# Prompt and sample tokens in separate products: one 512-column product per weight tile, and a packed fp32 product for the 32 sample tokens ahead of a slab's first k tile

## The chip, the cores and the metric

The kernel runs on one core of a Trainium2 chip. A core has five engines that run side by side, each through its own list of instructions in order, and meet only at semaphores: TensorE (PE in the profile; its weight loads are a row of their own, PEld), VectorE (DVE), ScalarE (ACT), GpSimd (POOL), and SyncE (SP), which here only issues transfers. Activations and weights lie in SBUF; TensorE writes its products to PSUM, eight banks of 512 float32 numbers in each of 128 partitions. The metric is the time of one execution in microseconds.

## The reference, cut to what matters

One inference step of two decoder layers, in float32. 512 prompt tokens and 8 x 4 sample tokens share all weights, so the kernel carries both as one block of T = 544 tokens.

```
def conv_ffn(x, hist, norm_g, w_up, conv_w, w_down):
    gate, val = jnp.split(rmsnorm(x, norm_g) @ w_up, 2, axis=-1)
    gconv, new_hist = causal_dwconv(gate, hist, conv_w)
    return (jax.nn.silu(gconv) * val) @ w_down, new_hist
layer 0:  x += [short conv | forgetting attention](rmsnorm(x) @ w_in0) @ w_out0;   x += conv_ffn(x)
layer 1:  x += conformer_conv(x)  (w_pw1, 31-tap conv, LayerNorm, w_pw2);         x += conv_ffn(x)
```

d_model is 1024, d_ff 2816. The products with the weight matrices are what the change is about; attention, convolutions and norms stay as they are.

## The kernel before

Activations lie transposed, channels on partitions and tokens along the row. A **slab** is 128 output channels of one product: it needs one load of a weight strip (`w_raw`, 8, 6 or 5 tiles of 128x128, 512 KB or less), and two passes over it. ScalarE copies it to fp32r, which rounds (`w_h`, line 791), and GpSimd subtracts that from the raw weights (`w_l`, line 664). The activations are split in the same way: `xa_h` and `xa_l` behind a norm, `h_h` and `h_l` for a hidden layer. A product is then w_h x_h + w_h x_l + w_l x_h, three fp32r products that give about float32 accuracy. `slab` (L1768) issues them on TensorE, and since a PSUM bank holds 512 numbers, each as two halves of 272 tokens: 6 matmuls for a weight tile (a "k tile"), 48 in a slab of 8 tiles.

There are 196 such slabs, in phases that `plan` lists: qkv 12, out 8, up00 24, down00 16, up01 20, down01 16, pw1 16, pw2 8, then up10, down10, up11, down11 as in the first feed-forward block. Slabs of down*0 have 6 tiles and of down*1 have 5, and two of them add into one result; all others have 8. The projections for the mixer's gates run inside the attention in a form of their own (L2019), which the change leaves alone.

What sets the order: four slots of weights, so the loads and the two splits run three slabs ahead. `load` on SyncE waits until GpSimd has split the slab that had the slot (semaphore `lo`). On ScalarE `ahead` makes the high half of slab s+3 while TensorE is at slab s, and waits for that slab's load and for the end of slab s-1. In an up phase even slabs are gate channels and odd ones value channels: VectorE scales the gate, runs its 3-tap convolution (to L1585), ScalarE takes the silu (L1022), GpSimd multiplies by the inverse norm (L738), VectorE multiplies with the value product (L1590), ScalarE and VectorE split the result (L1026, L1592). Results alternate between two pairs of PSUM banks.

In pw1, two slabs make a channel chunk c: VectorE makes `u` (L1655, L1657), and then u has to be copied, shifted by 0 to 3 rows, to `u_sh` for a convolution on TensorE (`pe_conv`, L2182 and L2185: packed products of 32 output rows each, four side by side). These are 16 small transfers for a chunk from SyncE (L591; for the first and last chunk 8 from SyncE and 8 from ScalarE, L1068). TensorE runs the convolution of chunk c behind the slabs of chunk c+1. SyncE's list is written out by hand: the shifts of chunk c come behind the load of slab 2c+8.

## Time and profile before

| | us |
|---|---|
| median of 3 runs (lowest, highest) | 1512.69 (1512.01, 1517.98) |
| the profiled execution's own time | 1527.78 |
| its span, first to last instruction | 1525.9 |
| TensorE busy | 1440.1 (94%) |
| GpSimd, VectorE, ScalarE busy | 587.1, 744.6, 473.0 |
| granted TensorE clock, mean | 0.971 of full |

The profile is of one execution, the runs are others. Busy times of different engines overlap. A matmul's recorded duration includes the time until its last result is out, so consecutive ones overlap; the time that a stream of matmuls takes is read from the distance between their starts. In the timeline view neighbours of one kind are merged: "x2" is two instructions, and the duration is that of the merged piece.

### The profile page before, as it was taken

What the parts mean: (1) busy time and instruction counts of PE and PEld (TensorE: products, weight loads), DVE (VectorE), ACT (ScalarE), POOL (GpSimd) and SP (SyncE); (2) the same over time, 40 slices, a digit from 0 to 9 for tenths busy, and PEclk for the clock granted to TensorE, in tenths of its full rate; (3) what the DMA queues carried; (4) which work ended last, traced back from release to release, by engine and by line L of the source; (5) the groups of instructions that cost most, each with busy time, mean ns of one, the idle gap of its engine ahead of it and who ended that gap; (6) DMA issues with size and microseconds to landing.
All of it is one profiled execution on the core that took longest, in us unless ns stands there. A gap on an engine that the chain in (4) does not pass through costs nothing. (4 is left out here: it accounts for less than half of the span.)

```text
span 1525.9 us, 34946 instructions
## 1 busy us (share of the span) xinstructions
PE 1440.1 (94%) x13997; PEld 1326.6 (87%) x13997; DVE 744.6 (49%) x1258; ACT 473.0 (31%) x678; POOL 587.1 (38%) x321
## 2 busy tenths in 40 slices
PE   6998898899799999999999999986999999999998
PEld 5896666666689999999999987864999999999998
DVE  5654766677443544203443369988345441044411
ACT  5374222222134222312223331116443322222221
POOL 3312222222232645445444344430435444445441
PEclk9999988999989999999999999997999999999999
DMA  5416777987732332233322446560313323323222
GB/s 177 125 52 217 244 250 256 316 281 232 237 100 69 100 93 69 84 97 96 89 70 61 131 124 158 145 159 15 109 56 92 93 70 94 107 79 91 62 78 73
DMA packets 246375, 192.56 MB, mean 126 GB/s; under 512 B 12129, under 2 KB 205106, under 8 KB 246186
## 3 DMA queue, kind: packets, MB, share of 16 engines
q1 hardware_dynamic: 244753, 188.71, 40.6%
q10 hardware_dynamic: 1373, 1.84, 0.5%
q8 instruction: 77, 1.26, 0.3%
q0 software_dynamic: 144, 0.52, 0.1%
q14 instruction: 28, 0.23, 0.0%
HBM read 173.03 MB, written 6.04 MB: 117 GB/s over the span
## 5 line engine op out<-in xcount | busy, mean ns | idle before, releaser
L664 POOL TENSOR_TENSOR w_l<-w_raw,w_h 128x1024 fp32r<-128x1024 f32 (+2 forms) x195 | 432.9, 2222 | 447.6 <-ACT w_h L791 418.8
L1768 PE MATMUL banks<-xa_h,w_h 128*128 128x272 f32 x1856 | 388.2, 290 | 4.5 <-DVE tmp L1590 3.3
L1768 PE MATMUL banks<-xa_h,w_l 128*128 128x272 f32 x1856 | 384.9, 289 | 0.0
L1768 PE MATMUL banks<-xa_l,w_h 128*128 128x272 f32 x1856 | 383.6, 288 | 0.0
L1768 PEld LDWEIGHTS banks<-xa_h,w_h 128*128 128x128 f32 x1856 | 293.3, 189 | 6.8 <-issue 5.5
L1768 PEld LDWEIGHTS banks<-xa_l,w_h 128*128 128x128 f32 x1856 | 292.6, 189 | 0.0
L1768 PEld LDWEIGHTS banks<-xa_h,w_l 128*128 128x128 f32 x1856 | 290.5, 189 | 0.0
L791 ACT ACTIVATE w_h<-w_raw 128x1024 fp32r<-128x1024 f32 (+2 forms) x193 | 185.1, 961 | 182.5 <-PE banks L1768 182.2
L1768 PE MATMUL banks<-h_h,w_h 128*128 128x272 f32 x960 | 202.4, 292 | 8.1 <-DVE h_l L1737 8.0
L1768 PE MATMUL banks<-h_h,w_l 128*128 128x272 f32 x960 | 200.7, 291 | 0.0
L1768 PE MATMUL banks<-h_l,w_h 128*128 128x272 f32 x960 | 200.2, 290 | 0.0
L1529 DVE TENSOR_TENSOR x<-banks,x 128x544 f32 (+1 forms) x48 | 34.8, 725 | 271.5 <-PE banks L1768 271.5
L1768 PEld LDWEIGHTS banks<-h_h,w_h 128*128 128x128 f32 x960 | 153.2, 191 | 10.0 <-issue 7.5
L1768 PEld LDWEIGHTS banks<-h_l,w_h 128*128 128x128 f32 x960 | 153.2, 191 | 0.0
L1768 PEld LDWEIGHTS banks<-h_h,w_l 128*128 128x128 f32 x960 | 152.0, 191 | 0.0
L738 POOL TENSOR_TENSOR sr<-sl,r_all 128x544 f32<-128x544 f32 x44 | 59.8, 1360 | 232.8 <-ACT sl L1022 232.8
L1022 ACT ACTIVATE sl<-cv 128x544 f32<-128x544 f32 x44 | 29.0, 659 | 276.8 <-DVE cv L1585 276.7
L685 POOL TENSOR_SCALAR sb<-sb,small 128x128 f32<-128x128 f32 (+3 forms) x32 | 34.7, 1083 | 180.0 <-DVE small L1336 180.0
L1152 DVE TENSOR_TENSOR gate<-banks,r_all 128x544 f32<-128x544 f32 x44 | 31.8, 724 | 110.5 <-PE banks L1768 104.7
L1590 DVE TENSOR_TENSOR tmp<-banks,sr 128x544 f32<-128x544 f32 x44 | 31.9, 725 | 107.5 <-POOL sr L738 107.5
L1262 DVE STREAM_TRANSPOSE k_grp<-k_grp 128x2048 f32<-128x2048 f32 x32 | 73.5, 2298 | 0.4 <-DMA k_grp<-in_cache_k 0.4
L1576 DVE SCALAR_TENSOR_TENSOR cv<-gate,params,cv 128x511 f32<-128x511 f32 x88 | 66.1, 751 | 12.7
(286 smaller groups left out, 1698.4 us busy)
## 6 DMA issues: line engine op xcount, KB each, us to landing
w_raw<-in_w_up SPq DMA_DIRECT2D x88, 512.0 KB, 3.6
k_grp<-in_cache_k SPq DMA_DIRECT2D x128, 256.0 KB, 4.1
v_pg<-in_cache_v SPq DMA_DIRECT2D x128, 256.0 KB, 5.2
w_raw<-in_w_in SPq DMA_DIRECT2D x24, 512.0 KB, 6.5
w_raw<-in_w_down SPq DMA_DIRECT2D x32, 384.0 KB, 3.1
w_raw<-in_w_pw SPq DMA_DIRECT2D x24, 512.0 KB, 4.1
w_raw<-in_w_down SPq DMA_DIRECT2D x32, 320.0 KB, 3.1
w_raw<-in_w_out SPq DMA_DIRECT2D x8, 512.0 KB, 6.3
```

The lines of the kernel that those rows point to most:

```text
L664: g.tensor_tensor(w_l[:, slot, 0:n], w_raw[:, slot, 0:n], w_h[:, slot, 0:n].bitcast(F32), ALU.subtract).then_inc(s_lo, 1)
L685: g.tensor_scalar(sb[:, k % 2, 0:n], sb[:, k % 2, 0:n], rinv[:, w:w + 1], None, ALU.mult).then_inc(s_pn, 1)
L738: g.tensor_tensor(sr[:, j // 2, :], sl[:, j // 2, :], r_all[:, :], ALU.mult)\
L791: A(w_h[:, slot, 0:n], w_raw[:, slot, 0:n], ACT.Copy).then_inc(s_hi, 1)
L1022: A(sl[:, b, :], cv[:, b, :], ACT.Silu).then_inc(s_sl, 1)
L1152: V.tensor_tensor(halves(dst), gview(b), halves(r_all[:, :]), ALU.mult).then_inc(s_free, 1)
L1262: V.transpose(k_grp[slot][:, at, :].rearrange("p g x -> p (g x)"), k_grp[slot][:, at, :].rearrange("p g x -> p (g x)")).then_inc(s_tk, 1)
L1529: V.tensor_tensor(halves(flat(x[:, ds(m, 1), :])), gview(q % 2), halves(flat(x[:, ds(m, 1), :])), ALU.add).then_inc(s_xnew, 1)
L1576: V.scalar_tensor_tensor(yp, gate[:, b, 0:TP - n], w, yp, ALU.mult, ALU.add)\
L1590: V.tensor_tensor(halves(tmp[:, b, :]), gview(1), halves(sr[:, b, :]), ALU.mult).then_inc(s_free, 1)
L1768: ins = mm(out[:, half, 0:HT], w, v[:, half * HT:(half + 1) * HT], start=first and t == 0 and n == 0, stop=last and t == phase.tiles - 1 a ...
```

## The change

Each product is split by tokens. The 512 prompt tokens are one matmul of 512 columns, which fills one bank, in place of two of 272. The 32 sample tokens are computed apart in plain fp32, from the raw weights, with the roles swapped: the tokens (128 channels x 32) are the stationary operand and the weight tile moves, 128 columns. `sample_part` packs four k tiles side by side, each into its own 32 partitions of PSUM, and a slab's tiles go round by round. ScalarE copies the 128x128 block with the four partial sums to SBUF (`tokens_read`), and `sample_turned` multiplies it by a constant 128x32 matrix (`four_q`, `four_f`), which adds up the four parts and turns the result back to channels by tokens, in the second bank right behind the 512 columns. So a slab's 544 columns are contiguous, and VectorE reads them as before, behind one more semaphore (`slab_done`).

The packed product stands ahead of a slab's first k tile, and the turn ahead of its last one. In the first slab of a phase (both of the first two where two slabs make a result) it comes behind the slab instead, and the turn in the slab that follows.

ScalarE makes a float32 copy of the sample columns (`xa_s`, `h_s`) beside the high half, and both halves are made for 512 tokens alone. Since TensorE now reads `w_raw`, a load waits for the packed product of the slab that had the slot (`sample_part`) instead of its low split. The silu moves behind the split of the odd slab. In pw1 the shifts of chunk c move on SyncE from behind the load of slab 2c+8 to ahead of that of slab 2c+6.

```diff
-                    hi, lo = moving(k)
+                    if t == 2 and isinstance(i, int) and i == 0 and j == phase.per_group and phase.name != "qkv":
+                        sample_turned(phase, 0, 0)
+                    if t == 0 and not late:
+                        sample_part(phase, i, j, moving)
+                    if t == phase.tiles - 1 and last and not late:
+                        if phase.name == "qkv" and i == 0 and j == 1:
+                            sample_turned(phase, 0, 0)
+                        sample_turned(phase, i, j)
+                    hi, lo, _ = moving(k)
                     wh, wl = w_h[:, j, t * P:(t + 1) * P], w_l[:, j, t * P:(t + 1) * P]
                     for n, (w, v) in enumerate(((wh, hi), (wh, lo), (wl, hi))):
-                        for half in range(2):
-                            ins = mm(out[:, half, 0:HT], w, v[:, half * HT:(half + 1) * HT],
-                                     start=first and t == 0 and n == 0,
-                                     stop=last and t == phase.tiles - 1 and n == 2)
+                        ins = mm(out, w, v[:, 0:TP], start=first and t == 0 and n == 0,
+                                 stop=last and t == phase.tiles - 1 and n == 2)
                 ins.then_inc(s_slab, 1)
+                if late:
...
+                    sample_part(phase, i, j, moving)
...
+            def sample_part(phase, i, j, moving):
+
+                q, first, last = (j // phase.per_group) % 2, j % phase.per_group == 0, j % phase.per_group == phase.per_group - 1
+                for t in range(phase.tiles):
+                    k, at = t + (0 if first else phase.tiles), 32 * (t % 4)
+                    xs = xs_in[:, k, :] if phase.name == "qkv" else moving(k)[2]
+                    ins = mm(by_token(q)[at:at + 32, :], xs, w_raw[:, j, t * P:(t + 1) * P],
+                             start=first and t < 4, stop=last and t >= phase.tiles - 4)
+                ins.then_inc(s_part, 1)
+
+            def sample_turned(phase, i, j):
+
+                q = (j // phase.per_group) % 2
+                pe.wait_ge(s_tok, phase.sums(i, j) + 1)
+                mm(wide_bank[q][:, TP:T], tok_of(phase)[:, q, :], (four_q if phase.name == "qkv" else four_f)[:, :],
+                   start=True, stop=True).then_inc(s_turn, 1)
...
+            def tokens_read(phase, i, j):
+
+                q, n = (j // phase.per_group) % 2, phase.sums(i, j)
+                act.wait_ge(s_part, phase.part(i, j) + 1)
+                if not (isinstance(n, int) and n < 2):
+                    act.wait_ge(s_turn, n - 1)
+                A(tok_of(phase)[:, q, :], by_token(q), ACT.Copy).then_inc(s_tok, 1)
...
                 for j in range(4):
                     ahead(split_high, ph["pw1"], i, j, last)
+                    tokens_read(ph["pw1"], i, j)
                     if j % 2:
...
+                if 6 <= s < 22 and s % 2 == 0:
+                    shifted(s // 2 - 3)
                 if s < 16:
                     load(ph["pw1"], i, j, cols(a["w_pw1"][0], i * (2 * P) + ((j % 2) * D + (j // 2) * P)))
                 else:
                     load(ph["pw2"], i, j, cols(a["w_pw2"][0], i * 512 + j * P))
-                if s >= 8 and s % 2 == 0:
-                    shifted(s // 2 - 4)
```

On TensorE, at the seam between two slabs of up11 (layer 1's second up product), before: the last tile's matmuls, two halves each, and straight on to the next slab.

```order
L1768 MATMUL banks<-xa_l,w_h 128x272 x2
L1768 MATMUL banks<-xa_h,w_l 128x272 x2
L1756 REGISTER_ALU
L1780 REGISTER_ALU [waits lo]
L1768 MATMUL banks<-xa_h,w_h 128x272 [waits free]
L1768 MATMUL banks<-xa_h,w_h 128x272
```

The same seam now. L1830 is the turn, L1822 the packed product (rows "128x512" are the prompt tokens):

```order
L1830 MATMUL banks<-four_f,tok_f 128x32 [waits sample_copied]
L1857 MATMUL banks<-xa_h,w_h 128x512
L1857 MATMUL banks<-xa_l,w_h 128x512
L1857 MATMUL banks<-xa_h,w_l 128x512
L1837 REGISTER_ALU
L1874 REGISTER_ALU [waits lo]
L1822 MATMUL banks<-w_raw,xa_s 32x128 [waits free]
L1822 MATMUL banks<-w_raw,xa_s 32x128 x7
L1857 MATMUL banks<-xa_h,w_h 128x512
```

Half as many large matmuls, nine small ones added, and a wait for ScalarE's copy inside the slab.

On SyncE in pw1, before: nine loads of weights (slabs 0 to 8), the shifts of chunk 0, then two loads, and the shifts of chunk 1.

```order
L414 DMA w_raw<-in_w_pw 128x8x128 [waits lo] x9
L591 DMA u_sh_140<-u 32x784 [waits conv_cleared,u]
L591 DMA u_sh_140<-u 32x784 x3
L591 DMA u_sh_140<-u 32x783 x4
L414 DMA w_raw<-in_w_pw 128x8x128 [waits lo] x2
L591 DMA u_sh_141<-u 32x784 [waits u]
```

And now:

```order
L441 DMA w_raw<-in_w_pw 128x8x128 [waits sample_part] x6
L621 DMA u_sh_147<-u 32x784 [waits conv_cleared,u]
L621 DMA u_sh_147<-u 32x784 x3
L621 DMA u_sh_147<-u 32x783 x4
L441 DMA w_raw<-in_w_pw 128x8x128 [waits sample_part] x2
L621 DMA u_sh_148<-u 32x784 [waits u]
```

The loads of slabs 6, 7 and 8 have moved from ahead of the first shifts to behind them, and so on for every chunk.

On ScalarE in pw1's loop, the odd slab before: high split of the weights three slabs ahead, then the sigmoid.

```order
L790 ISA [waits raw0]
L791 ACTIVATE w_h<-w_raw 128x1024 [waits slab]
L1076 ISA
L1078 ISA [waits constants,free]
L1078 ACTIVATE sg<-sg,params 128x544
```

Now the copy for the turn stands between them, and with it behind the wait for that load (`raw0`):

```order
L820 ISA [waits raw0]
L821 ACTIVATE w_h<-w_raw 128x1024 [waits slab]
L839 REGISTER_ALU
L841 REGISTER_ALU [waits sample_part]
L842 ACTIVATE tok_f<-banks 128x128 [waits sample_turned]
L1127 REGISTER_ALU
L1129 ISA [waits constants,free]
L1129 ACTIVATE sg<-sg,params 128x544
```

So the copy of slab s waits for the weights of slab s+3.

## Rows read from the trace of the kernel before

**Rows 1.** The page: busy us of the engines, share of the span, instructions

```profile
PE 1440.1 (94%) x13997; PEld 1326.6 (87%) x13997; DVE 744.6 (49%) x1258; ACT 473.0 (31%) x678; POOL 587.1 (38%) x321
```

**Rows 2.** Busy time by stage (up01, then pw1): stretch, its length, busy us (instructions), clock

```profile
695.00:815.00 120.00, 120.00 (x960) 120.00 (x959) 52.66 (x109) 30.66 (x39) 58.45 (x29) 1.00 0.27 78
883.00:1018.00 135.00, 128.87 (x1401) 109.54 (x1399) 116.45 (x138) 30.22 (x44) 58.57 (x25) 1.00 0.57 146
```

**Rows 3.** Timeline, TensorE in up01: start, us, engine, line, operation, shapes

```profile
700.14 0.41 PE L1768 MATMUL banks<-xa_h,w_h 128*128 128x272 f32 x2
...
702.65 0.41 PE L1768 MATMUL banks<-xa_l,w_h 128*128 128x272 f32 x2
```

**Rows 4.** The same, gate projections of 288 and 256 columns, fp32r

```profile
299.78 0.30 PE L2019 MATMUL banks<-xa_h,w_h 128*128 128x288 f32 x1
...
301.79 0.30 PE L2019 MATMUL banks<-xa_h,w_h 128*128 128x288 f32 x1
...
282.47 0.28 PE L2019 MATMUL banks<-xa_l,w_h 128*128 128x256 f32 x1
...
284.01 0.28 PE L2019 MATMUL banks<-xa_h,w_l 128*128 128x256 f32 x1
```

**Rows 5.** The same, plain fp32 products of 512 columns

```profile
53.68 1.02 PE L1853 MATMUL banks<-suf,ones 128*128 128x512 f32 x2
54.54 1.02 PE L1852 MATMUL banks<-lf_k,later 128*128 128x512 f32 x2
```

**Rows 6.** The same, packed fp32 products: 32 of 128 columns in the attention

```profile
303.12 1.06 PE L1952 MATMUL banks<-v_pg,pr 128*8 128x128 f32 x32
```

**Rows 7.** The same, packed convolution in pw1, steps of 508 and 504 columns and 32

```profile
912.01 0.24 PE L2185 MATMUL banks<-u_sh,w_sh 128*32 128x32 f32 x5
...
912.93 0.24 PE L2185 MATMUL banks<-u_sh,w_sh 128*32 128x32 f32 x5
```

**Rows 8.** The same, from a slab to the packed convolution and back to a slab

```profile
964.03 0.41 PE L1768 MATMUL banks<-xa_h,w_l 128*128 128x272 f32 x2
964.37 0.16 PEld L2182 LDWEIGHTS banks<-u_sh,w_sh 128*32 128x32 f32 x8
...
968.89 0.47 PE L2185 MATMUL banks<-u_sh,w_sh 128*32 128x32 f32 x30
...
969.28 0.30 PEld L1768 LDWEIGHTS banks<-xa_h,w_h 128*128 128x128 f32 x2
...
969.52 0.32 PEld L1768 LDWEIGHTS banks<-xa_l,w_h 128*128 128x128 f32 x2
```

**Rows 9.** The same, an unpacked fp32 product of 16 columns

```profile
237.46 0.30 PEld L1959 LDWEIGHTS banks<-small,own 128*128 128x128 f32 x2
...
237.59 0.18 PEld L1924 LDWEIGHTS banks<-ident,small 128*32 128x32 f32 x1
```

**Rows 10.** Timeline, a slab pair of up01 on VectorE and ScalarE

```profile
701.09 0.72 DVE L1152 TENSOR_TENSOR gate<-banks,r_all 128x544 f32<-128x544 f32 x1 [5.17 <-PE banks L1768]
...
708.33 0.66 ACT L1026 ACTIVATE h_h<-tmp 128x544 f32 x1 [1.48 <-DVE tmp L1590]
```

**Rows 11.** Timeline of pw1: SyncE's issues, and ScalarE's first shifts

```profile
934.03 11.03 SPq L591 DMA_DIRECT2D u_sh<-u  x16
945.11 1.32 SPq L414 DMA_DIRECT2D w_raw<-in_w_pw  x2
...
902.06 6.55 ACTq L1068 DMA_DIRECT2D u_sh<-u  x8
```

**Rows 12.** The page: weight loads of pw1, KB each, median us from issue to landing

```profile
w_raw<-in_w_pw SPq DMA_DIRECT2D x24, 512.0 KB, 4.1
```

**Rows 13.** Timeline of pw1: VectorE and ScalarE at a chunk's end, and the next sigmoid

```profile
930.65 0.71 DVE L1152 TENSOR_TENSOR ua<-banks,r_all 128x544 f32<-128x544 f32 x1
...
932.14 0.75 ACT L1078 ACTIVATE sg<-sg,params 128x544 f32<-128x544 f32 x1 [8.60 <-DVE sg L1653]
...
950.31 0.75 ACT L1078 ACTIVATE sg<-sg,params 128x544 f32<-128x544 f32 x1 [9.32 <-DVE sg L1653]
```

More of the change, by code:

```diff
@@ L106, in plan @@
         slab, groups[residual] = p.slab1, p.group1
+    part = sums = 0
+    for p in phases.values():
+        if p.name != "gates":
+            p.parts0, p.sums0 = part, sums
+            part, sums = part + p.slabs, sums + p.slabs // p.per_group
     return phases
@@ L197, in build @@
         base = top[0]
+        xa_s, _ = place("xa_s", [P, DC, T], F32, xa_at)
+        h_s, _ = place("h_s", [P, HALF[0], T], F32, hh_at)
         x_rows, _ = place("x_rows", [P, 5, D], F32, hh_at)
@@ L219, in build @@
         s_row, _ = place("s_row", [TS, 2, 4 * P], F32)
-        cum, _ = place("cum", [NH, T], F32)
+        cum, cum_at = place("cum", [NH, T], F32)
         w_top = lambda at: at + 2 * DC * P * 4
@@ L243, in build @@
         cnm, _ = place("cnm", [NH, NH, TS], F32, R1 + 4 * CH)
+        xs_in, _ = place("xs_in", [P, DC, TS], F32, hl_at)
+        tok_q, _ = place("tok_q", [P, 2, P], F32, hl_at + 1024)
+        four_q, _ = place("four_q", [P, TS], F32, hl_at + 2048)
+        tok_f, _ = place("tok_f", [P, 2, P], F32, cum_at)
+        four_f, _ = place("four_f", [P, TS], F32, cum_at + 1024)
         sc2 = [sc, sc_b]
@@ L332, in build @@
         s_zero, s_hln = sem("zeros"), sem("qk_ln")
+        s_part, s_tok, s_turn, s_xs, s_four = (sem(n) for n in (
+            "sample_part", "sample_copied", "sample_turned", "sample_x", "four_ones"))
         s_cz, s_tap, s_wsh, s_cvp, s_cvr = (sem(n) for n in (
@@ L352, in build @@
         halves = lambda ap: ap.rearrange("p (h t) -> p h t", h=2)
-        gview = lambda b: pair[b][:, :, 0:HT]
+        hview = lambda b: pair[b][:, :, 0:HT]
+        wide_bank = [pair[b].rearrange("p k c -> p (k c)") for b in range(2)]
+        gview = lambda b: wide_bank[b][:, 0:T]
+        by_token = lambda b: wide_bank[b][:, TP + P:TP + 2 * P]
+        tok_of = lambda phase: tok_q if phase.name == "qkv" else tok_f
         par = lambda name, k: params[:, ds(k + prow[name][0], 1)]
@@ L847, in _ @@
             A(fw_h[:, :, :], fw[:, :, :], ACT.Copy).then_inc(s_fw, 1)
+            for n in range(2):
+                tokens_read(ph["qkv"], 0, n)
             root(0)
@@ L996, in turn @@
                         ahead(split_high, phase, i, j, last)
+                        if j % phase.per_group == phase.per_group - 1:
+                            tokens_read(phase, i, j)
                         if stage in NORM and j % phase.per_group == phase.per_group - 1:
@@ L1147, in inv_rms, with slab_done, scaled @@
                 dve.wait_ge(s_r, k + 1)
-            def scaled(dst, s, b):
-                dve.wait_ge(s_slab, s + 1)
-                V.tensor_tensor(halves(dst), gview(b), halves(r_all[:, :]), ALU.mult).then_inc(s_free, 1)
+            def slab_done(phase, i, j):
+                dve.wait_ge(s_slab, phase.slab(i, j) + 1)
+                dve.wait_ge(s_turn, phase.sums(i, j) + 1)
+            def scaled(dst, phase, i, j, b):
+                slab_done(phase, i, j)
+                V.tensor_tensor(dst, gview(b), r_all[:, :], ALU.mult).then_inc(s_free, 1)
+            V.memset(banks[:, 1, :], 0.0).then_inc(s_four, 1)
             clear_sum(0)
+            dve.wait_ge(s_cst, 15)
+            V.tensor_reduce(four_q[:, :], ident[:, :].rearrange("p (c x) -> p x c", c=4), AX.X, ALU.add).then_inc(s_four, 1)
             dve.wait_ge(s_gn, 1)
@@ L1555, in ffn @@
                             e = lambda lo, hi: ext_f[:, ds(kc, 1), :, lo:hi].rearrange("p a b t -> p (a b) t")
-                            scaled(gate[:, b, :], pu.slab(i, 2 * b), 0)
+                            scaled(gate[:, b, :], pu, i, 2 * b, 0)
                             dve.wait_ge(s_free, pu.group(i, 2 * b) + 1)
@@ L1650, in chunk @@
                 new = lambda ap: ap.rearrange("p (b t) -> p b t", t=NT)
[L1651 to L1653 removed]
+                scaled(ua[:, b, :], ph["pw1"], i, 2 * b, 0)
+                slab_done(ph["pw1"], i, 2 * b + 1)
+                V.tensor_tensor(sg[:, b, :], gview(1), r_all[:, :], ALU.mult).then_inc(s_free, 1)
                 dve.wait_ge(s_sig, c + 1)
@@ L1758, in slab @@
                     bank_free(phase, i, j // phase.per_group, g)
-                out = pair[(j // phase.per_group) % 2]
+                out = wide_bank[(j // phase.per_group) % 2][:, 0:TP]
+                late = isinstance(i, int) and i == 0 and j < phase.per_group
                 for t in range(phase.tiles):
```

85 lines of the change are left out of this document (54 added, 31 removed).

## The prediction

> **What bounds the kernel now.** I read the engines' busy times first, then the busy times by stage, then the timeline inside a stage, and last the timeline at the places where TensorE changes from one kind of product to another. The busy times say that TensorE works 1440 of 1526 us and no other engine more than half of the span [rows 1]. By stage it is sharper: in up01, 120 us long, TensorE is busy for all 120, at a granted clock of 1.00 (2.4 GHz), the next engine (GpSimd) for 58 [rows 2]. So in the slab stages the time is the number of TensorE's matmuls times the distance between their starts, and nothing that the change takes from VectorE or ScalarE (6% narrower splits) is worth anything there. The one exception is pw1: VectorE is busy 116 of 135 us [rows 2], and a chunk's `ua` starts there right behind the last tap, with the product long finished.
>
> The distance: from 700.14 to 702.65 us ten pairs start, so 2.51 us for 20 matmuls, 0.1255 us each [rows 3]. A slab of 8 tiles is 48 of them, 6.01 us; of 6 tiles 4.51, of 5 tiles 3.76. 272 columns at 2.4 GHz would be 0.113 us, so a matmul pays 0.012 us on top.
>
> **Part 1, the prompt product: a saving.** Three matmuls of 512 columns replace six of 272 for a tile. The trace has no fp32r product of 512 columns. The nearest: 288 columns start every 0.134 us (2.01 us for 15), 256 every 0.1185 us (1.54 us for 13) [rows 4]; at 2.4 GHz they would be 0.120 and 0.107. The excess is 0.014, 0.012 and 0.012 us. Taken as a fixed amount, 0.0125, a 512-column product starts every 0.213 + 0.0125 = 0.226 us. Taken as a share (11%) it is 0.237. From the other side, plain fp32 products of 512 columns, which make four passes each, start every 0.86 us [rows 5], 0.215 us a pass, with hardly any excess. I take 0.226, since a weight load goes with each product whatever its width, and keep 0.215 and 0.237 as ends. A tile then costs 0.678 instead of 0.753 us; a slab of 8 tiles 5.42 instead of 6.01, a saving of 0.59 (6 tiles: 0.44, 5 tiles: 0.37).
>
> Here a page of the Trainium skill would give another sum: "TensorE: Matmul & The Clock Gate", section "Back-to-back issue gap", has a spacing of N/2.4 GHz plus 2.5 ns. At 272 columns that is 0.116 us, and the trace has 0.1255, so the trace does not agree there; at 512 it would be 0.216 us. That is rival A below, by its own rows.
>
> **Part 2, the packed sample product: a cost.** A slab has 8 fp32 products of 128 moving columns, in rounds of four that run side by side. Exactly such rounds stand in the attention: 32 instructions are 4 groups of four products, two instructions a product, 1.06 us with 0.27 of it the tail of the last [rows 6]; 7 distances between half groups are (1.06 - 0.27 - 0.02) = 0.77 us, so 0.22 a group. Their stationary operand is 8 wide and here it is 32; the convolution's rounds are 32 wide, and a step of 508 + 32 columns takes 0.92 us [rows 7], where four passes of 540 columns are 0.90. So no more than a few ns for the wider load. Two groups: 0.44 us. A slab of 6 or 5 tiles pays two groups as well, the second one half empty.
>
> **Part 3, the change of mode: the cost that decides.** Between the full array and packed products TensorE stands still. Slab to packed: the last full matmul starts at 964.16 (964.03 and one distance) and would let the next start at 964.285; the first packed weight load starts at 964.37 [rows 8], so 0.09 us empty, and some 0.03 for that load. Packed to slab: the last packed product starts at 969.16 (968.89 + 0.47 less its 0.2 us), its 32 columns take 0.03; the next full weight load starts at 969.28, 0.09 later; it takes 0.11 before its product can start, since no other product covers it (the second load starts with the first product, at 969.39) [rows 8]. So 0.12 + 0.20 = 0.32 us for each slab. From below, if the two switches were hidden, it is 0; the rows give no case of that, so I take 0.32.
>
> The skill speaks to the same place: "TensorEngine Tiling (Array Packing)", section "Key Properties", says that changing the tiling mode, not just the tile, drains the TensorE. By that rule the change pays twice for each slab. The trace agrees, with 0.09 us empty at either seam.
>
> **Part 4, the turn.** A product of a 128x128 fp32 stationary with 32 columns. The nearest row has 16: its second load ends, and the next product's load begins, at 237.595, 0.03 us after its first product started at about 237.565 [rows 9], and a following full load then needs its 0.11 uncovered. 0.14, with 16 more columns 0.15 us. For each result: one a slab, in the down phases one for two slabs. From below 0.03 (all loads covered), from above 0.24 (both loads uncovered). Its wait: ScalarE copies when the packed product is done, 0.75 us into the slab, and the turn is wanted 5.5 us into it. What can stand in front on ScalarE is the last slab's work: in an up phase `h_h` ends 7.9 us after `gate` starts [rows 10], that is 1.7 us into the next slab but one; with 0.25 for the added sample copy, 1.05 for the high split and 0.3 for the copy (estimates, from the 0.66 for 544 columns of `h_h`), it is done 3.3 us in. Covered, by 2 us. Between the phases nothing new is late: the first turn comes 2 us later, while the inverse norm is what VectorE waits for.
>
> **The sum outside pw1.** 8 tiles: 5.42 + 0.44 + 0.32 + 0.15 = 6.33, against 6.01: +0.32, for 116 slabs +37. 6 tiles: 4.07 + 0.44 + 0.32 + 0.08 = 4.91 against 4.51: +0.40, for 32 slabs +13. 5 tiles: 3.39 + 0.84 = 4.23 against 3.76: +0.47, for 32 slabs +15. Where a phase begins, two packed products stand next to each other and share their switches: 12 phases, -4. Together +60 us. The copies and one more semaphore on VectorE and ScalarE lie beside it.
>
> **Part 5, pw1: a wait that is made.** There, TensorE has slack of about 1 us a chunk, which would hide its 2 x 0.32. But the order on SyncE makes a chain. From `u` of chunk c, the 16 shifts take 11.0 us to issue; before, two loads that nobody needed soon followed them [rows 11]. Now the load of slab 2c+6 stands behind them, ScalarE's split of it ahead of the copy for slab 2c+3, that copy ahead of the turn, and the turn ahead of that slab's last tile, without which chunk c+1 has no value half. So from `u` to `u`: 10.5 (shifts; 10.1 to 11.0) + 4.1 (load lands [rows 12]) + 1.1 (split) + 0.4 (copy) + 1.1 (turn, last tile and its end) + 0.8 (scaling, as `ua`) + 1.9 (sigmoid and `u`: 932.14 to the first shift at 934.03) [rows 11, 13] = 19.9 us. Before, the sigmoids of two chunks (932.14 and 950.31) are 18.2 apart [rows 13]. Six chunks pay some 1.9: 11 us. In the first one ScalarE issues 8 shifts itself, 6.55 us [rows 11], with the copy of slab 2 behind them: 6 us more. Together +18 (ends: +5, if the loads land at once, +35, if TensorE's clock falls too).
>
> **The numbers.** The profiled execution took 1527.8 us (1525.9 and 1.9 around it). 1527.8 + 60 + 18 = 1605.8. The runs' median stands to that execution as 1512.7 to 1527.8, 0.990, so I predict 1590 us.
>
> **Rivals.**
> A. The wide product pays almost no excess, as fp32 does (0.215 a pass [rows 5]). For it: the excess has only been seen at 256 to 288 columns. Against: it doesn't shrink from 256 to 288. Each 8-tile slab saves 24 x 0.010 = 0.25 more, 6 tiles 0.19, 5 tiles 0.16: 29 + 6 + 5 = 40. 1527.8 + 38 = 1566, times 0.99: 1550 us. At 0.237 instead it is +42, and 1631.
> B. Faster: the switches are hidden, because packed loads and products slip in while the full array is still draining, and A holds as well. Then the 0.32 is gone (-54 over 180 slabs, net of the 4) and 40 more: 60 - 40 - 54 = -34, pw1 as forecast +18: -16, 1497 us. It decides below 0.07 us for both switches: with A's price a slab of 8 tiles can afford 6.01 - 24 x 0.216 - 0.44 - 0.15 = 0.24, one of 6 tiles 0.10, one of 5 nothing, 31 us in all; less 18 for pw1, over 180 slabs, 0.07. With my price of the product a slab can afford nothing. Against: both seams show the gap [rows 8].
> C. ScalarE's copy is late in the up phases, where its list holds a silu and a split that wait for the value chain. For it: 2 us of cover only, and the chain's start shifts by the turn of the gate slab. It would cost some 1 us in each of 44 pairs: 1635 us. Against: the silu stands behind the copy.
>
> **Chances.** Forecast 0.60, A 0.20, B 0.06, C 0.10; 0.04 for others (a lower clock in pw1, lost time in the first phase). Slower by over 0.5%, about what a measurement of this kernel can tell from no change: 0.92; within it 0.02; faster 0.06. The range is 1538 to 1640: it takes in A with both ends of the turn, and C, and leaves out B. The forecast's own range is 1570 to 1612.
>
> **What the profile after would show.** The 512-column matmuls start every 0.226 us (A: 0.216). Slabs of up01 follow each other every 6.33 us, of down00 every 4.9. Between the last 512-column start of a slab and the first of the next lie 0.226 + 0.76 us. TensorE stays busy in up01 with no idle before the turn (C: idle there, released by ScalarE). In pw1 TensorE waits at the turn of odd slabs for ScalarE's copy, some 2 to 3 us, and the sigmoids stand 20 us apart; the wait for `u_sh` is gone. I am wrong if a slab of up01 takes less than 6.01 us, or if pw1 grows by less than 5 us.

## The result and the profile after

The changed kernel takes 1633.57 us (median of 4 runs, 1631.66 to 1634.12), the kernel before 1515.34 in the same comparison (4 runs, 1512.01 to 1518.71): a ratio of 1.0778, 95% interval 1.0746 to 1.0810. It is slower by 118 us, where 77 were forecast (1590 from 1512.7); the range, 1538 to 1640, holds it, the forecast's own narrower range, 1570 to 1612, does not. The profiled execution took 1633.58 us, its span 1631.7.

The page's busy times (columns as in [rows 1]):

```profile
PE 1538.9 (94%) x12917; PEld 1143.2 (70%) x12917; DVE 690.6 (42%) x1262; ACT 515.5 (32%) x923; POOL 573.9 (35%) x321
```

TensorE issues 1080 matmuls and as many weight loads fewer, and is busy for 99 us more. By stage, first 120 us of up01, then pw1 from its first to its last slab (columns as in [rows 2]):

```profile
705.00:825.00 120.00, 120.00 (x781) 92.21 (x780) 45.66 (x100) 33.59 (x65) 55.04 (x28) 1.00 0.27 79
918.00:1077.70 159.70, 143.22 (x1301) 94.36 (x1299) 88.13 (x144) 33.88 (x61) 49.78 (x23) 0.96 0.48 124
```

Up01 is still bound by TensorE alone, at the full clock. Pw1 has more idle time on TensorE than before, and the granted clock there is 0.96 instead of 1.00 (0.99 in a second profile of before). The seam between two slabs of up01, from the timeline:

```profile
744.69 0.39 PE L1857 MATMUL banks<-xa_l,w_h 128*128 128x512 f32 x1
...
748.40 0.39 PE L1857 MATMUL banks<-xa_h,w_l 128*128 128x512 f32 x1
748.63 0.30 PE L1830 MATMUL banks<-four_f,tok_f 128*128 128x32 f32 x2
748.77 0.47 PE L1857 MATMUL banks<-xa_h,w_h 128*128 128x512 f32 x1
749.09 0.39 PE L1857 MATMUL banks<-xa_l,w_h 128*128 128x512 f32 x1
749.32 0.40 PE L1857 MATMUL banks<-xa_h,w_l 128*128 128x512 f32 x1
749.64 0.64 PE L1822 MATMUL banks<-w_raw,xa_s 128*32 128x128 f32 x16
750.22 0.50 PE L1857 MATMUL banks<-xa_h,w_h 128*128 128x512 f32 x1
750.55 0.40 PE L1857 MATMUL banks<-xa_l,w_h 128*128 128x512 f32 x1
```

Three prices can be read off.

- Product: from 744.69 to 748.40 sixteen distances, 0.232 us each.
- Turn: from 748.63 to 748.77, 0.14 us, and then the next product's follower comes after 0.32 instead of 0.23 (749.09): 0.225 in all.
- Packed product with both seams: 749.32 to 750.55 is 1.23 us for what would be two distances (0.46) without it: 0.766.

A slab is 24 x 0.232 + 0.766 + 0.225 = 6.56 us; the trace has 6.553 from slab to slab in up01, against 6.013 before.

For the balance over the whole program I took the kernel before once more in a profile (1507.88 us, first experiment), since its first profiled execution was 15 us above the median of its runs. The second one is 7 us below the 1515.3 of the comparison, so the differences below add up to a little more than 118. Each stage from the first start of its large matmuls to the last, in us:

| stage | before | after | difference |
|---|---|---|---|
| qkv | 98.1 | 102.2 | +4.1 |
| attention, to the first `out` slab | 292.6 | 281.6 | -11.0 |
| out, pw2 | 50.1, 53.8 | 54.3, 58.6 | +9.0 |
| up00, up10 | 146.4, 149.3 | 162.4, 163.8 | +30.5 |
| up01, up11 | 120.1, 120.1 | 130.5, 130.7 | +21.0 |
| down00, down10 (6 tiles) | 72.0, 72.0 | 80.1, 80.1 | +16.2 |
| down01, down11 (5 tiles) | 66.7, 66.5 | 83.1, 75.3 | +25.2 |
| pw1, and from it to pw2 | 133.0, 33.3 | 159.6, 35.4 | +28.7 |

The sum is +123.7, the spans differ by 125.7 (1506.0 and 1631.7).

### The profile page after: what moved, and what is told of

Same layout as the page of the kernel before. It is cut to its first block, busy times and chain, and to the rows that moved or that the text cites. A ratio compares the mean times of both kernels' runs of the same rounds, so it can differ in the third digit from the quotient of the medians.

```text
span 1631.7 us, 33584 instructions
## 1 busy us (share of the span) xinstructions
PE 1538.9 (94%) x12917; PEld 1143.2 (70%) x12917; DVE 690.6 (42%) x1262; ACT 515.5 (32%) x923; POOL 573.9 (35%) x321
## 3 DMA queue, kind: packets, MB, share of 16 engines
q10 hardware_dynamic: 1373, 1.84, 0.4%
## 4 chain that ended last, share of the span: by engine, by line
PE 81%; DVE 6%; DMA 3%; SPq 3%; issue 3%; ACT 3%; ACTq 1%; DVEq 0%
PE banks L1857 58%; PE banks L1822 6%; PE banks L2114 4%; SPq L621 2%; PE banks L1993 2%; PE banks L1830 2%; PE banks L2047 1%; PE banks L2277 1%; DMA w_raw<-in_w_pw 1%; PE banks L2087 1%; PE banks L2064 1%; DVE k_grp L1325 1%; PE banks L2001 1%; DVE suf L1267 1%; DMA v_pg<-in_cache_v 1%
## 5 line engine op out<-in xcount | busy, mean ns | idle before, releaser
L1857 PE MATMUL banks<-xa_h,w_h 128*128 128x512 f32 x928 | 388.3, 418 | 0.0
L1857 PE MATMUL banks<-xa_l,w_h 128*128 128x512 f32 x928 | 368.6, 397 | 0.0
L1857 PE MATMUL banks<-xa_h,w_l 128*128 128x512 f32 x928 | 367.7, 396 | 0.0
L1857 PEld LDWEIGHTS banks<-xa_h,w_h 128*128 128x128 f32 x928 | 176.2, 190 | 54.3 <-issue 22.0
L1857 PE MATMUL banks<-h_h,w_h 128*128 128x512 f32 x480 | 203.7, 424 | 9.3 <-DVE h_l L1801 9.2
L1857 PEld LDWEIGHTS banks<-xa_h,w_l 128*128 128x128 f32 x928 | 175.7, 189 | 40.1
L1857 PEld LDWEIGHTS banks<-xa_l,w_h 128*128 128x128 f32 x928 | 176.2, 190 | 31.2
L1857 PE MATMUL banks<-h_l,w_h 128*128 128x512 f32 x480 | 191.2, 398 | 0.0
L1857 PE MATMUL banks<-h_h,w_l 128*128 128x512 f32 x480 | 191.0, 398 | 0.0
L1857 PEld LDWEIGHTS banks<-h_h,w_h 128*128 128x128 f32 x480 | 91.5, 191 | 44.1 <-issue 22.0
L1857 PEld LDWEIGHTS banks<-h_h,w_l 128*128 128x128 f32 x480 | 91.3, 190 | 21.2
L1830 PEld LDWEIGHTS banks<-four_f,tok_f 128*128 128x128 f32 x304 | 56.5, 189 | 39.7 <-ACT tok_f L842 27.2
```

Source lines behind the costliest of these rows:

```text
L1830: mm(wide_bank[q][:, TP:T], tok_of(phase)[:, q, :], (four_q if phase.name == "qkv" else four_f)[:, :], start=True, stop=True).then_inc(s_t ...
L1857: ins = mm(out, w, v[:, 0:TP], start=first and t == 0 and n == 0, stop=last and t == phase.tiles - 1 and n == 2)
```

## The experiments

Ratios are against the runs of the kernel before in the same comparison. The edited kernels were compared with the kernel before there, not with the changed one itself. The kernel before had a median of 1518.6 to 1520.5 us in those comparisons and 1515.3 in the first, so a difference from 1633.6 is uncertain by some 5 us (by the ratios the edited kernels come out 1 to 6 us lower). It rests above all on the stages in the profiles. Where TensorE alone sets the pace and an edit touches nothing, they agree within 0.1 us (up01 of the changed kernel and of five edited ones: 130.5 to 130.6). Stages with waits differ more without an edit in them: up10 took 163.8 us in the changed kernel and 165.1 and 165.2 in two edited ones, and pw1 159.6 and 163.5 (experiment 12).

**1. The kernel before again** (no edit).

> The kernel before once more, with a profile. Theory 1: the attention stage (from the last qkv slab to the first out slab) took 306.8 us in the first profile only because that execution was 15 us above the median of its kernel; here it should be about 290 us, the time about 1513 us, and all slab stages as before (6.01, 4.51 and 3.76 us a slab). Then the change gave nothing back there. Rival: the stage is again about 307 us, and the changed kernel's 281.6 us is a gain of some 25 us that the change makes in the attention, while its slabs cost more than the difference of the medians.

1507.88 us. Attention took 292.6 us, so of the 25 us that the first two profiles showed between them, 14 belonged to that one execution. 11 are left. They are probably real, but their size is loose: the stage took 281.6 us in the changed kernel and 278.0 to 288.3 in the eleven edited ones, against 292.6 and 306.8 in the two executions of before. So neither the theory (nothing given back) nor the rival (some 25 us) is right. The attention stage of before (second profile) and after, busy times and clock:

```profile
118.30:410.90 292.60, 255.25 (x4363) 191.46 (x4362) 191.77 (x353) 82.45 (x159) 78.58 (x56) 0.96 0.80 268
```
```profile
123.40:405.00 281.60, 252.19 (x4363) 189.89 (x4361) 191.44 (x353) 81.42 (x163) 78.59 (x56) 0.97 0.81 275
```

The same 4363 matmuls, hardly any difference in clock. TensorE's waits in it (us in total, times, longest), before and then after:

```profile
PE banks L1952 <- issue: 10.9, 6, 2.6
...
PE banks L1952 <- DMA v_pg<-in_cache_v: 3.0, 4, 1.1
```
```profile
PE banks L2047 <- DMA v_pg<-in_cache_v: 2.2, 3, 1.2
```

The waits at the value pages' products (L1952, now L2047) went from 13.9 to 2.2 us; for 10.9 of them the profile shows no releaser ("issue"). They stand in the first profile of before as well (10.1 and 3.3), and are shorter where the products are split (6.7 us in experiment 4, whose stage took 288.3). That is where the 11 us are, but what made those waits short no run of mine tells.

**2. Two seams a slab in place of one.**

```diff
-                    if t == 0 and not late:
-                        sample_part(phase, i, j, moving)
+                    if t == 0 and not late:
+                        sample_part(phase, i, j, moving, range(4))
+                    if t == phase.tiles // 2 and not late:
+                        sample_part(phase, i, j, moving, range(4, phase.tiles))
```

(`sample_part` takes the tiles as a range and signals behind the last one.)

> The changed kernel with the packed product of a slab in two pieces: the first four tiles ahead of the first k tile, the others in the slab's middle; no product is added. So 180 slabs change from full array to packed and back twice instead of once. Theory: a pair of switches costs 0.32 us (0.12 into the packed product, 0.20 out of it): 180 x 0.32 = +58 us, with the tail of a single piece up to +65, so 1692 to 1699 us; the slab of up01 grows from 6.55 to 6.87 us. Rival: the switch is hidden and the 0.77 us of the packed product are its own matmuls: +0 to 5 us.

1687.85 us, ratio 1.1102 (1.1027 to 1.1177): +54, a little under the 58 to 65 expected (pw1 grew by 1.1 us only). Up01 goes from 130.5 to 136.8 us, a slab from 6.553 to 6.887, +0.333. One of the two pieces in the timeline:

```profile
753.43 0.40 PE L1860 MATMUL banks<-xa_h,w_l 128*128 128x512 f32 x1
753.75 0.43 PE L1822 MATMUL banks<-w_raw,xa_s 128*32 128x128 f32 x8
754.11 0.50 PE L1860 MATMUL banks<-xa_h,w_h 128*128 128x512 f32 x1
754.45 0.40 PE L1860 MATMUL banks<-xa_l,w_h 128*128 128x512 f32 x1
```

Half a packed product takes 1.02 - 0.464 = 0.55 us here, the whole one 0.77: so 0.22 for a group of four and 0.33 for the seams, as forecast. Rival B (hidden switches) is out.

**3. The place: the middle of the slab.** The condition `t == 0` becomes `t == phase.tiles // 2`.

> The changed kernel with the packed product ahead of a slab's middle k tile instead of its first one. Theory: the place costs nothing by itself, since both seams are between full-array and packed products there too: up01 again 6.55 us a slab, pw1 within 3 us, time within 5 us of the changed kernel. Rival 1: at the slab's front the switch is partly joined with the waits for the weights and the bank, so the middle is slower by 0.05 us a slab or more (10 us and up), or faster by as much. Rival 2: loads wait for the packed product, which comes 3 us later, and pw1 and the 5-tile slabs lose 5 to 15 us.

1640.57 us, ratio 1.0781 (1.0728 to 1.0834). Up01 is 130.5 us again, the seams have one price in both places. Down01 takes 85.4 instead of 83.1, which fits rival 2 (loads start later). Pw1 takes 163.7 instead of 159.6, but it took 163.5 in experiment 12 as well, where no product moved. The ratio is that of the changed kernel (1.0778), so that the front is the better place is not shown.

**4. The turn issued twice.** `sample_turned` has a loop of two around its matmul.

> The changed kernel with every turn issued twice in a row (the second writes the same again): 164 more fp32 products of 32 columns. The turn was forecast at 0.15 us (one uncovered load of 0.11 behind it) and the trace after shows 0.225 us. Theory: what was missing is a second uncovered load, the one of the turn itself, 0.11 us: then a second turn adds 0.1 to 0.2 us, 16 to 33 us in all. Rival: the turn's own product and its load are hidden and the whole 0.225 us is the seam with the products around it: the second turn adds under 0.05 us, up to 8 us in all.

1672.61 us, ratio 1.0997 (1.0945 to 1.1050): +39. Up01's slab is 6.787, +0.234, more than the 0.1 to 0.2 of the theory and far from the rival's 0.05.

```profile
751.71 0.39 PE L1859 MATMUL banks<-xa_h,w_l 128*128 128x512 f32 x1
751.94 0.53 PE L1831 MATMUL banks<-four_f,tok_f 128*128 128x32 f32 x4
752.30 0.48 PE L1859 MATMUL banks<-xa_h,w_h 128*128 128x512 f32 x1
```

From the turns to the next product it is 0.36 us, with one turn it was 0.14. So a plain fp32 product on a full 128x128 stationary costs 0.22 to 0.23 us though only 32 columns move. Each turn is two instructions with a weight load of 128x128 each (304 loads for the 152 turns with `four_f`). By the 0.86 us for 512 columns [rows 5] the columns would be 0.054 us; two uncovered loads of 0.11 us would be the 0.22. No run separates the loads from the rest of the turn.

**5. Other widths.** In all phases but qkv the three products of a tile are 512, 448 and 384 columns wide, but for a slab's last tile. The kernel leaves out the low parts of the last tokens.

```diff
...
+                        c = TP if phase.name == "qkv" or end else (TP, 448, 384)[n]
+                        ins = mm(out[:, 0:c], w, v[:, 0:c], start=first and t == 0 and n == 0,
...
```

> The changed kernel with narrower products in all phases but qkv: of a tile's three, w_h x_h stays 512 columns wide, w_h x_l takes 448 and w_l x_h 384 (a slab's last tile stays as it is); the low parts of the last tokens are left out of the result. It measures the distance of fp32r products at two more widths. Theory 1 (the excess grows with the width: through 0.1255 us at 272 and 0.232 at 512 columns goes the line 0.0045 us + 0.445 ns a column): 0.204 us at 448 and 0.175 at 384. Theory 2 (a fixed 0.0125 us as forecast, and a step only near 512): 0.199 and 0.1725 us. Theory 3 (a share of 11%): 0.207 and 0.178.

1552.31 us in the one execution taken; it does less work, so only its distances are of use.

```profile
700.16 0.36 PE L1859 MATMUL banks<-xa_l,w_h 128*128 128x448 f32 x1
700.36 0.34 PE L1859 MATMUL banks<-xa_h,w_l 128*128 128x384 f32 x1
700.53 0.40 PE L1859 MATMUL banks<-xa_h,w_h 128*128 128x512 f32 x1
...
702.00 0.36 PE L1859 MATMUL banks<-xa_l,w_h 128*128 128x448 f32 x1
```

Three triples take 1.84 us, 0.613 each. Theory 1 gives 0.232 + 0.204 + 0.175 = 0.611, theory 2 at most 0.604, theory 3 0.622 (0.617 with the 0.232 measured at 512). One by one, over all of up01's, the distances are 0.202 to 0.203 at 448 columns and 0.175 at 384. The excess over columns at 2.4 GHz grows with the width: 0.012 us at 272, 0.015 at 384, 0.016 at 448, 0.019 at 512. The distance is about 0.0045 us + 0.445 ns a column.

**6. Pw1's order on SyncE.** The shifts of a chunk behind the load of slab 2c+6.

```diff
-                if 6 <= s < 22 and s % 2 == 0:
-                    shifted(s // 2 - 3)
+                if 7 <= s < 20 and s % 2 or s == 20:
+                    shifted((s - 6) // 2)
```

> The changed kernel, with one edit on SyncE in pw1: the shifts of chunk c stand behind the load of slab 2c+6 (ahead of that of slab 2c+7), so that this load no longer waits for them. Theory of the prediction (the chain from u over the shifts, the load of slab 2c+6 and ScalarE's split and copy to the turn): TensorE's waits of 2 to 4 us at the turn in pw1 go, and the kernel is 12 to 18 us faster than the changed one (1633.6), so about 1618 us. Rival (pw1 is longer because TensorE's work there grew and VectorE holds the chunks up, whatever the order): at most 3 us.

First the changed kernel itself, where one chunk's shifts hold up the next chunk in pw1 (timeline; the idle time before an instruction and its releaser stand in brackets):

```profile
975.11 0.75 ACT L1129 ACTIVATE sg<-sg,params 128x544 f32<-128x544 f32 x1 [2.24 <-DVE sg L1717]
...
977.77 10.83 SPq L621 DMA_DIRECT2D u_sh<-u  x16
988.64 1.32 SPq L441 DMA_DIRECT2D w_raw<-in_w_pw  x2
993.00 1.06 ACT L821 ACTIVATE w_h<-w_raw 128x1024 fp32r<-128x1024 f32 x1 [12.99 <-DMA w_raw<-in_w_pw]
993.96 0.26 ACT L842 ACTIVATE tok_f<-banks 128x128 f32<-128x128 f32 x1
994.27 0.64 PE L1830 MATMUL banks<-four_f,tok_f 128*128 128x32 f32 x2 [3.06 <-ACT tok_f L842]
994.72 0.78 PE L1857 MATMUL banks<-xa_h,w_h 128*128 128x512 f32 x1
995.29 0.63 PE L1857 MATMUL banks<-xa_l,w_h 128*128 128x512 f32 x1
...
997.34 0.75 ACT L1129 ACTIVATE sg<-sg,params 128x544 f32<-128x544 f32 x1 [3.12 <-DVE sg L1717]
```

It is the forecast chain, link by link: shifts, load, split, copy, turn, sigmoid. And behind the 3 us of idling TensorE's products start 0.43 us apart (995.29 to 995.72) instead of 0.23: the granted clock is at its lower level, 1.2 GHz, for part of the stretch (a mean of 0.76 from 988 to 998 us). TensorE's waits at the turn in pw1, in the changed kernel and with this edit:

```profile
PE banks L1830 <- ACT tok_f L842: 15.7, 6, 3.9
```
```profile
PE banks L1830 <- ACT tok_f L842: 6.5, 2, 4.1
```

1621.53 us, ratio 1.0657 (1.0585 to 1.0729): -12. Pw1 is 150.4 instead of 159.6, and from there to pw2 2 us less. Four of the six waits are gone, and the six intervals between sigmoids behind the second one are 18.0 to 18.7 us, once 19.6, instead of 20.3 to 22.2. The chain is shown, and its price: 11 us of the 29 by which pw1 and the stretch to pw2 had grown. It is not all of the growth. Pw1 is still 17.4 us longer than before, 11 of them in its first four slabs (45.5 us against 34.4), where the two waits that are left stand. Over the five chunks that follow TensorE takes 1.2 us a chunk more than before, about what the split costs it in two slabs (2 x 0.54).

**7. The copy first on ScalarE.**

```diff
-                    ahead(split_high, ph["pw1"], i, j, last)
                     tokens_read(ph["pw1"], i, j)
+                    ahead(split_high, ph["pw1"], i, j, last)
```

(and so in the residual and up phases)

> The changed kernel, with one edit on ScalarE: in all phases but qkv the copy of the partial sums stands ahead of the high split of the slab three further on, so that it doesn't wait for that slab's load. Theory: all waits of the turn for the copy go, in pw1, in the first turns of up00 and up10 and in down01: 27 us of waits on 12 occasions are listed for the changed kernel, and the time falls by 18 to 28 us, to about 1611 us. Rival 1: only pw1's go, since the first turns wait for something else: 12 to 18 us. Rival 2: the waits only move to what is late next (the low split, VectorE's chunk): under 5 us.

1626.42 us, ratio 1.0695 (1.0623 to 1.0767): -7 where I had expected 18 to 28, between what the two rivals give (12 to 18, under 5). Pw1 takes 151.6 us, but 5 us of it come back between pw1 and pw2 (40.6 against 35.4). I had overlooked that the sigmoid stands behind the same split: in pw1 ScalarE still waits 51.8 us for the loads (72.4 in the changed kernel), and VectorE now 21.2 for the sigmoid (7.6). In the first turns of up00 and up10 the waits only shrink (2.5 to 1.6, and 3.9 to 3.0 us), since ScalarE is held there by the inverse norm's root, which stands ahead of the copy.

**8. Both edits on order.**

> The changed kernel with the two edits on order alone: SyncE's shifts behind the load of slab 2c+6 in pw1, and ScalarE's copy ahead of the high split. Alone they gave 12 us (1621.5) and 7 us (1626.4). Theory: both break the same chain in pw1 (the early copy only halfway, since the sigmoid still stands behind the split), so they don't add there: 1616 to 1620 us, the early copy adding the 3 us of the first turns of up00 and up10. Rival: they break different waits and add: 1614 us or less.

1613.19 us, ratio 1.0633 (1.0582 to 1.0684), -20: the measured gains add (12 + 7), against my theory, though it is missed by 3 us only, less than these comparisons can tell. The stages say the same of pw1 and the stretch to pw2: 195.0 us in the changed kernel, 183.7 and 192.2 with one edit (11.3 and 2.8 less), 181.3 with both (13.7 less). Pw1, with the edit on SyncE alone and then with both:

```profile
917.20:1067.70 150.50, 141.57 (x1301) 96.58 (x1299) 82.06 (x144) 34.03 (x61) 57.34 (x24) 0.95 0.50 128
```
```profile
913.80:1059.20 145.40, 137.47 (x1300) 93.52 (x1299) 100.46 (x142) 33.82 (x61) 62.33 (x24) 0.99 0.52 132
```

The same instructions, TensorE busy for 4.1 us less, at a mean clock of 0.99 instead of 0.95, which is worth up to 6 us. So the 5.1 us that the second edit adds in pw1 can all be the clock. Whether the edit or chance raised it, one profile of each doesn't tell, and that the two edits break different waits is not shown.

**9. Packed products in pairs.**

```diff
+                pairs = phase.name != "qkv"
+                late = late or pairs and j % 2 == 0
...
+                    if t == 2 and pairs and phase.per_group == 1 and j % 2:
+                        sample_turned(phase, i, j - 1)
```

> The changed kernel with the packed products in pairs: in all phases but qkv an even slab has its packed product behind its last k tile and the odd slab that follows has its own in front, so that two packed products stand next to each other; an even slab's turn comes in the odd slab, ahead of its third tile. No product is added or left out. Theory (a pair of switches costs 0.32 us, the split packed product having shown +0.333 a slab): 60 pairs of 8-tile slabs less the 7 that stood together before, and 24 more pairs in the down phases, 77 x 0.32 = 25 us less than the changed kernel, about 1609 us. Rival: the price lies in the packed product and not in the seams, and the turn of the even slab waits where it stands now: 0 to 5 us slower.

1641.02 us, ratio 1.0787 (1.0735 to 1.0839): +7 where -25 was expected. Up01 did what the theory says (127.4 instead of 130.5; a pair of slabs 0.33 less):

```profile
747.51 0.40 PE L1861 MATMUL banks<-xa_h,w_l 128*128 128x512 f32 x1
747.83 1.08 PE L1822 MATMUL banks<-w_raw,xa_s 128*32 128x128 f32 x32
748.84 0.50 PE L1861 MATMUL banks<-xa_h,w_h 128*128 128x512 f32 x1
749.18 0.40 PE L1861 MATMUL banks<-xa_l,w_h 128*128 128x512 f32 x1
```

But down00 and down10 grew from 80.1 to 85.5 us, down01 from 83.1 to 92.2 and down11 from 75.3 to 79.7. In down00, TensorE waits for a copy that stands behind a late split:

```profile
669.02 0.84 ACT L821 ACTIVATE w_h<-w_raw 128x768 fp32r<-128x768 f32 x1 [7.58 <-DMA w_raw<-in_w_down]
669.77 0.26 ACT L842 ACTIVATE tok_f<-banks 128x128 f32<-128x128 f32 x1
...
670.08 0.41 PE L1830 MATMUL banks<-four_f,tok_f 128*128 128x32 f32 x2 [0.69 <-ACT tok_f L842]
```

**10. Pairs with the copy first.**

> The version with paired packed products (1641.0 us, 7 slower than the changed kernel, though its up01 was 3.1 us shorter) with the early copy added: ScalarE copies the partial sums ahead of its next high split. Theory: pairing does save its seams, 0.33 to 0.44 us a pair, and lost them again in the down phases because an even slab's packed product now ends the slab, the load that waits for it comes 5 us later, the split waits for that load and the copy for the split: with the copy in front, down00 and down10 fall from 85.5 to 77 or 78 us each, and the kernel is at 1592 to 1601 us. Rival: the down phases are longer for another reason (the seams cost there what they cost in pairs): down00 stays at 85 us and the kernel at 1630 us or more.

1600.75 us, ratio 1.0549 (1.0490 to 1.0607). Down00 and down10 are 78.1 us, as expected, and down11 is 73.4 instead of 75.3: the pairs save their seams there too once the copy doesn't wait for a load. Down01, with 83.8 us, gains nothing against the 83.1 of the changed kernel.

**11. All three edits** (pairs not in pw1).

> All three edits on the changed kernel: early copy, paired packed products except in pw1, and in pw1 the shifts of a chunk behind the load of slab 2c+6. Theory: 12 us from pw1, 3 from the first turns, 21 to 30 from the seams (67 or 68 pairs), so 1588 to 1598 us, still 5% slower than before: a slab pair of 8 tiles in up01 at about 12.76 us against 12.03, since the wide product saves only 0.45 us a slab and the packed products and turns alone cost 0.44 and 0.23. Rival: the seams are what makes the split slow, and with half of them gone it comes within 2% of the kernel before (1550 us or less).

1590.24 us, ratio 1.0486 (1.0433 to 1.0539). It is the best version of the split that I ran, and still 5% slower than the kernel before.

**12. The histories' rows ahead of the last loads of down01.**

```diff
-                    with sp.Fori(0, pd.turns) as i:
+                    with sp.Fori(0, pd.turns - (2 if rows_too else 0)) as i:
+                        down_loads(i)
...
+                        down_loads(2)
+                        down_loads(3)
```

> The changed kernel with the two transfers of the convolution's histories (c_row) issued on SyncE ahead of the last eight weight loads of down01 instead of behind them. Theory: down01 grew by 16.4 us and its twin down11, without histories, by 8.8, because weight loads now wait for the packed product of the slab that had their slot (before: for its low split, some three slabs earlier), and what stands behind the loads in SyncE's list is issued that much later: c_row at 890.2 us of the changed kernel, 55 us into down01, against 41 us before, and TensorE waits 4.0 us for it at L2259. With the transfers moved that wait is gone, down01 falls from 83.1 to 79 us, and the whole time by 4 us, to about 1630 us. Rival: TensorE waits there for the states' rows behind them (L2229, 2.2 us) or for the banks, and down01 stays within 1 us of 83.

1629.73 us, ratio 1.0728 (1.0708 to 1.0749), -4. TensorE's wait of 4.0 us for the histories is gone, and down01 falls from 83.1 to 76.9 us, more than expected. Pw1 is 3.9 us longer (163.5) and up10 1.3; what made them so no run tells. SyncE's issues in the changed kernel, and with the edit:

```profile
839.11 50.89 SPq L441 DMA_DIRECT2D w_raw<-in_w_down  x12
890.21 0.82 SPq L602 DMA_DIRECT2D c_row<-in_state_conv_c  x2
```
```profile
837.32 9.48 SPq L441 DMA_DIRECT2D w_raw<-in_w_down  x4
847.02 0.82 SPq L605 DMA_DIRECT2D c_row<-in_state_conv_c  x2
```

## Why the forecast was right, and by how much it was short

**Direction and mechanism held, the size was short.** The measured 1633.6 us lies outside the forecast's own range and next to the 1635 of rival C and the 1631 of a wide product at 0.237 us. Neither of these happened: the number came from several terms that were too small and one, the attention, that went the other way. (Two slips of the working, 1 us each: the parts outside pw1 add up to 61, not 60, and from 18.2 to 19.9 us is 1.7 a chunk, not 1.9.) The wide products save less than the packed products, seams and turns cost. Per 8-tile slab: saved 6.013 - 24 x 0.232 = 0.445 us, paid 0.766 + 0.225 = 0.991. Even with free seams and free turns the groups' 0.44 us would eat the saving, which is why the three edits together don't come near the kernel before.

**Part 1, the prompt product, was mis-sized.** I forecast 0.226 us from a fixed excess of 0.0125; it is 0.232 because the excess grows with the width (experiment 5). Neither rule of the prediction, fixed or a share, was right; the truth lies between, and rival A (0.216) is out. 0.14 us a slab, 0.11 and 0.09 for the shorter ones: 23 us over the slabs outside pw1. The fused product hardly saves anything by being one: of the 0.019 us by which it is cheaper than two halves (0.251), 0.0045 are the instruction and 0.0142 the 32 columns that moved elsewhere. The formula that I had weighed from the Trainium skill ("TensorE: Matmul & The Clock Gate", section "Back-to-back issue gap"), N/2.4 GHz plus 2.5 ns, is what that section gives for a matmul by itself. It fits neither the 272 columns nor any wider product of this stream: 0.216 at 512 against 0.232.

**Parts 2 and 3, packed product and seams, held:** 0.766 us against 0.76, and experiment 2 separates them as 0.22 a group and 0.33 for the seams (forecast 0.22 and 0.32). The drain that the Trainium skill names ("TensorEngine Tiling (Array Packing)", section "Key Properties") agrees with the trace: the first packed product starts 0.32 us behind the last wide one (749.32 to 749.64) where the next wide one would have started after 0.23, and the product behind it pays the rest. 9 pairs in up01 that share it give back 3.1 us.

**Part 4, the turn, was mis-sized:** 0.225 instead of 0.15. I read the price from a row with one visible load and let the other be covered; experiment 4 fits both being uncovered. It is close to the stated upper end, 0.24. 0.075 us for 148 results outside pw1 is 11 us. That its wait is covered held in steady state: there is no idle time before the turn in up01, so rival C didn't happen there. It did in the first turns of up00 and up10 (2.5 and 3.9 us), where I had written that nothing new is late.

**What the prediction didn't have: loads that wait for TensorE.** I followed the new wait of `load` on the packed product only in pw1. In down01 it moved everything behind the loads in SyncE's list some 15 us back (the histories are issued 55.5 us into the stage instead of 40.9), and TensorE waited 4.0 us for the histories. Experiment 12 takes 6.2 us out of the stage, most of the 7.6 by which down01 grew more than down11.

**Part 5, pw1: the chain held, the time it was compared with did not.** The growth is 26.6 us, and 2 behind it, against 18. The chain was forecast at 19.9 us from sigmoid to sigmoid, and it is 20.3 to 20.6, once 22.2. But I compared it with 18.2, which belongs to the first profile of before. In the second the last five intervals are 17.1 to 17.5 us. What differs is VectorE: some of its taps took much longer in the first profile, for which neither trace shows a cause. One tap's line in pw1, first and second profile (busy us, mean ns), and pw1 in the second (columns as in [rows 2]):

```profile
L1670 DVE SCALAR_TENSOR_TENSOR sg<-u,params,sg 128x487 f32<-128x487 f32 x7 | 14.3, 2039 | 0.0
```
```profile
L1670 DVE SCALAR_TENSOR_TENSOR sg<-u,params,sg 128x487 f32<-128x487 f32 x7 | 5.0, 715 | 0.0
```
```profile
868.50:1001.50 133.00, 129.66 (x1397) 109.60 (x1396) 89.52 (x144) 30.23 (x44) 61.29 (x25) 0.99 0.59 152
```

So VectorE as pw1's limit (116 of 135 us) and TensorE's slack of 1 us a chunk hold for the first execution only; in the second TensorE is busy for 129.7 of 133.0 us. Pw1 and the stretch to pw2 took 171.4 us in the first profile and 166.2 in the second, and 195.0 after: on its own base the forecast of 18 met 23.7, and 5 us are the base. The other 6 lie mainly in the first two chunks (9.1 us where 6 were forecast) and behind the last one (2.2, forecast at nothing). The clock, which I had named only as an upper end, is within these: at a mean of 0.96 over 159.7 us it takes up to 6 us, at 0.99 before up to 1.3; no run separates it. The wait for `u_sh` was forecast to go and fell from 4.7 us (9.6 in the first profile) to 2.0.

**The balance.** Forecast 78 us (60 + 18); + 23 + 11 for the two sizes, + 12 for what is left outside pw1 (first turns with 6.4 us and down01 with 7.6 are the parts known), + 11 for pw1 and behind it, - 11 in the attention: 124, as measured between the two profiles. The attention's gain has no cause shown.

## What to carry to other kernels

A wider matmul that replaces two saves little when the time goes with the columns: price the columns that leave and the instructions that go apart, and compare both with the smallest possible cost of what must be added. Before moving a tile's last reader to another engine, go down the list of the engine that waits for it: all that stands behind the wait moves too (here some 15 us). Read the stage that carries an exception from more than one execution: pw1's limit in the first profile was not there in the second. And a short fp32 product on a full stationary can cost far more than its columns: 0.22 us here, where 32 columns alone would be 0.054.

## What the runs showed of the hardware that I hadn't expected

- fp32r products follow each other at about 0.0045 us + 0.445 ns a column (272, 384, 448 and 512 columns measured, at a granted clock of 1.00), while a plain fp32 product of 512 columns takes 0.86 us [rows 5].
- A turn of 32 columns costs 0.225 us, a second one right behind it 0.22 to 0.23 again.
- Going from wide products to a packed one and back costs 0.33 us in two different measurements: a second pair of changes adds 0.333 us a slab (experiment 2), and two packed products side by side take 0.33 less (experiment 9).
- An idle time of 3.06 us in pw1 is followed by products at the lower clock, 0.43 us apart instead of 0.23, so that wait cost more than its length.
- VectorE's taps of 487 columns took 2.04 us each in one execution and 0.72 in another of the same kernel.
